# The sample tile beside tile 0, interleaved last tiles, squares summed in pairs and the bias added by VectorE in a streaming encoder layer

**Profiler page.** The page is one execution under the profiler, slowest core; times in us unless marked ns, Lnnn a source line. Parts: engine busy times, 40 slices in busy tenths (PEclk is TensorE's granted clock), DMA queues, the critical chain, the costliest instruction groups (busy, mean ns, idle before and its releaser), DMA issues.

```text
span 6664.3 us, 105331 instructions; the slowest of 8 cores (6602.4 to 6664.3 us)
## 1 busy us (share of the span) xinstructions
PE 6265.2 (94%) x34114; PEld 2854.4 (43%) x34114; DVE 3320.3 (50%) x5236; ACT 1964.5 (29%) x3323; POOL 168.6 (3%) x287
## 2 busy tenths in 40 slices
PE   6888999999999999999999999999999999999787
PEld 2333444444444444444444444444444444444444
DVE  3443555444554555545554455545455465453544
ACT  1212323223232332323332232322323233332322
POOL 1120000000000000000000000000000000000000
PEclk9999999999999999999999999999999999999887
DMA  9998445554454544545455454555445553455766
GB/s 203 209 206 208 130 146 143 149 163 128 136 145 148 157 121 146 146 148 148 127 143 150 150 144 136 141 149 164 129 135 145 148 163 117 144 145 149 204 154 212
DMA packets 544319, 1021.47 MB, mean 153 GB/s; under 512 B 61232, under 2 KB 69552, under 8 KB 543792
## 3 DMA queue, kind: packets, MB, share of 16 engines
q1 hardware_dynamic: 488096, 884.74, 44.8%
q0 software_dynamic: 55696, 130.00, 10.5%
HBM read 986.90 MB, written 88.10 MB: 161 GB/s over the span
## 4 chain that ended last, share of the span: by engine, by line
PE 82%; DMA 12%; DVE 2%; issue 2%; SPq 1%; ACT 0%; another core or an unknown queue 0%; DVEq 0%; POOLq 0%; POOL 0%; ACTq 0%
PE ps L441 79%; PE ps L440 3%; DMA wring<-wall 3%; DMA yT<-h 3%; DMA h<-xT 2%; DMA wring<-wbf 2%; DMA wbf<-wring 2%; SPq L463 1%; DMA Vr<-cv 0%; DVE h L614 0%; DVE hid L633 0%; DVE hid L611 0%; DVE tbuf L575 0%; DVE tbuf L571 0%; DVE um L594 0%
## 5 line engine op out<-in xcount | busy, mean ns | idle before, releaser
L441 PE MATMUL ps<-um,wring 128*128 128x512 bf16 (+1 forms) x19040 | 4151.9, 374 | 145.3 <-DVE um L594 47.6
L441 PEld LDWEIGHTS ps<-um,wring 128*128 128x128 bf16 x19040 | 1796.3, 99 | 2304.3 <-issue 290.5
L441 PE MATMUL ps<-hid,wring 128*128 128x512 bf16 (+1 forms) x7072 | 1545.4, 370 | 41.9 <-DMA wring<-wbf 17.5
L441 PEld LDWEIGHTS ps<-hid,wring 128*128 128x128 bf16 x7072 | 668.1, 99 | 834.7 <-issue 63.8
L628 ACT ACTIVATE tbuf<-ps 128x512 f32<-128x512 f32 (+1 forms) x748 | 429.8, 575 | 1742.5 <-PE ps L441 1614.4
L630 DVE SCALAR_TENSOR_TENSOR tbuf<-tbuf,ps 128x512 f32<-128x512 f32 (+1 forms) x748 | 490.7, 656 | 894.8 <-ACT tbuf L628 883.4
L565 DVE TENSOR_SCALAR tbuf<-ps 128x512 f32<-128x512 f32 (+1 forms) x119 | 79.0, 664 | 1211.1 <-PE ps L441 1210.8
L633 DVE TENSOR_TENSOR hid<-tbuf,ps 128x512 bf16<-128x512 f32 (+1 forms) x748 | 490.3, 657 | 115.9 <-PE ps L441 109.5
L441 PE MATMUL ps<-sq,onesn 128*128 128x512 bf16 (+1 forms) x952 | 331.0, 386 | 176.6 <-ACT sq L588 160.0
L601 ACT ACTIVATE um<-ps 128x512 f32<-128x512 f32 (+1 forms) x272 | 156.5, 575 | 976.1 <-PE ps L441 976.1
L738 ACT ACTIVATE PT<-ps 128x1024 bf16<-128x1024 f32 x310 | 315.4, 1023 | 383.7 <-PE ps L440 371.2
(11 more groups left out here) (85 smaller groups left out, 2844.9 us busy)
## 6 DMA issues: line engine op xcount, KB each, us to landing
wring<-wbf SPq DMA_DIRECT2D x3168, 256.0 KB, 2.8
wring<-wall POOLq DMA_DIRECT2D x198, 256.0 KB, 12.2
wbf<-wring SPq DMA_DIRECT2D x198, 256.0 KB, 10.0
yT<-h POOLq DMA_DIRECT2D x16, 2048.0 KB, 14.5
h<-xT POOLq DMA_DIRECT2D x15, 2048.0 KB, 15.4
pT<-pT POOLq DMA_DIRECT2D x16, 256.0 KB, 5.2
h<-xT SPq DMA_DIRECT2D x1, 2048.0 KB, 33.5
kT<-ckT POOLq DMA_DIRECT2D x4, 512.0 KB, 10.5
```

What stands on the lines that cost most here:

```text
L441: return e.matmul(o, lhsT=l, rhs=r, start=st_, stop=sp_)
```

**Timings so far.**

| what | before |
|---|---|
| median of 3 runs (us) | 6645.84 |
| lowest and highest run (us) | 6643.68, 7401.19 |
| profiled execution, its own time (us) | 6665.82 |
| span of the profiled core 0 (us) | 6664.3 |
| spans of the 8 cores (us) | 6602.4 to 6664.3 |
| mean granted TensorE clock, core 0 | 0.965 |
| TensorE matmul busy (us, share) | 6265.2, 94% |
| weight load busy (us, share) | 2854.4, 43% |
| VectorE busy (us, share) | 3320.3, 50% |
| ScalarE busy (us, share) | 1964.5, 29% |
| moved by DMA (MB, mean GB/s) | 1021.47, 153 |

**Reference program.**

```python
h = x                                                     # (frames, 1024)
h += 0.5 * post1(SwiGLU_1(pre1(h)))                       # hidden width 2816
u  = pre_m(h); z = u @ w_in                               # q|k|v|x_in|B|C|gate_att|gate_conv
A  = attention(q, k, v)       # own chunk of 64 and the 8 before it, bias by clipped distance
Bc = B * causal_depthwise_conv3(C * x_in)
m  = sigmoid(gate_att) * (A @ w_att_out) + sigmoid(gate_conv) * (Bc @ w_conv_out)
h += post_m(m @ w_out)
h += 0.5 * post2(SwiGLU_2(pre2(h)))
h += post_ple(sigmoid(h @ w_ple_gate) * (p @ w_ple_proj))
# pre and post are RMS norms: y = x * rsqrt(mean(x*x) + eps) * g
```

**Modification.** Several edits in one. The sample becomes tile 0.5: it is placed beside tile 0, takes its weights from tile 0's slabs in the ring, and keeps its data in part of a buffer that is otherwise used from tile 2 on. The scheduler orders the last two prompt tiles by TensorE work done, tile 15 being held 60 us of work behind tile 14; low-priority work is ordered by its distance to the next matmul; slabs are loaded in order. Of every four slabs one is not written back in tile 0 but in tile 1, which reads its f32 weights again. The input of tile 0 comes in four pieces. For the norms, ScalarE writes squares in f32, VectorE adds two chunks, and one ones-matmul sums the pair. The bias of a scores block is added in place by VectorE instead of by identity matmuls. Constants and caches are loaded after given steps of tile 0, and the hidden chunks of the SwiGLU are stored in a rotated order.

```diff
+        if tile in self.level and not load:
+            self.spent[tile] = self.spent.get(tile, 0.0) + (dur if eng == "pe" else 0.0)
+            it.prio = (late, min(self.level), self.spent[tile] + self.level[tile])
...
+        for it in reversed(self.items):
+            it.dist = 1e3
+            for s in it.succ:
+                d = 0.0 if s.eng == "pe" and s.prio[0] == 0 else s.dur + s.dist
+                it.dist = min(it.dist, d + (0.0 if s.tile == it.tile else 15.0))
+            if it.prio[0] is True:
+                it.prio = (True, it.dist, it.tile, it.prio[2])
...
+                    if ok and it.load and it.prio[2] != nextld.get(it.tile, 0):
+                        ok = False
                     if ok and it.load:
                         r = lt.index(it.tile)
-                        cap = (7, 6, 1)[min(r, 2)] if it.tile else 12
+                        cap = (7, 6, 1)[min(r, 2)] if it.tile else 9
                         if r == 1 and lt[0] == 0:
-                            cap = 4 if loads[0] < 12 else 2
+                            cap = 5
...
+        if NT > 2:
+            plan.level = {NT - 2: 0.0, NT - 1: 60.0}
...
+                again = s % 4 == 3
+                if tile == 0 or (tile == 1 and again):
                     dma(tile, "pool", lambda e: [e.dma_start(out=dst(), in_=wall[s])],
-                        lambda: "wq%d" % b.idx, (), (b,), nb, 188e3, load=True, seq=s)
-                    dma(tile, "sp", lambda e: [e.dma_start(out=wbf[s], in_=dst())],
-                        lambda: "wb%d" % b.idx, (b,), (("wbf", s),), nb, 321e3)
+                        lambda: "wq%d" % b.idx, (("h0", DC - 1),) if tile == s == 0 else (), (b,), nb, 148e3, load=True, seq=s)
+                    if tile == int(again):
+                        dma(tile, "sp", lambda e: [e.dma_start(out=wbf[s], in_=dst())],
+                            lambda: "wb%d" % b.idx, (b,), (("wbf", s),), nb, 321e3)
...
+        flat2 = hbuf[2][:].rearrange("p c t -> p (c t)")
+        SMF = flat2[:, 512:1728]
+        SM = SMF.bitcast(BF16)
+        VN = flat2[0:16, 1728:2752].bitcast(BF16).rearrange("p (q f) -> p q f", f=512)
+        CK = [kT[:, :, 512:1024], flat2[:, 2752:3776].bitcast(BF16).rearrange("p (c k) -> p c k", k=512)]
+        CV = Vr[:, 4:8, :]
...
+                self.p = "s" if sample else i % 2
+                self.hi = 2 if sample else i % 3
+                self.pi = 1 if sample else i % 2
+                self.h = flat2[:, 0:512].rearrange("p (c t) -> p c t", t=TS) if sample else hbuf[self.hi]
+                self.hn = "hs" if sample else "h%d" % self.hi
...
-                    b = slab(self.i, self.gb // SLAB)
+                    b = slab(int(self.i), self.gb // SLAB)
...
-        def stat(t, st, sq, c):
+        def stat(t, st, c, src, skeys, scale, hold=(), late=False):
+
+            a = Buf("tb")
+            if c % 2 == 0:
+                t.sqa = a
+            op(t.i, "act", tA(t) + 0.03, lambda e: e.activation(
+                out=tbv(a, t.W), in_=src(), func=AF.Square, scale=scale), skeys, (a,), hold=hold, late=late)
+            if c % 2 == 0:
+                return
+            sq, b = Buf("sq"), t.sqa
+            op(t.i, "dve", tD(t), lambda e: e.tensor_tensor(
+                out=sqt[:, sq.idx, 0:t.W], in0=tbv(a, t.W), in1=tbv(b, t.W), op=ALU.add), (a, b), (sq,), late=late)
+
             def mms():
                 return [(bank(st)[:, 0:t.W], (st,), onesn[:], ("onesn",), sqt[:, sq.idx, 0:t.W], (sq,),
-                         c == 0, c == DC - 1, False)]
+                         c == 1, c == DC - 1, False)]
             pe(t.i, t.mm, [mms], ("onesn", sq), (st,), late=-1)
 
         def pre(t, gi, dst, dkey):
             st, rstd = Buf("bk"), Buf("tb")
             for c in range(DC):
-                sq = Buf("sq")
-                op(t.i, "act", tA(t) + 0.03, lambda e, c=c, sq=sq: e.activation(
-                    out=sqt[:, sq.idx, 0:t.W], in_=t.h[:, c, 0:t.W], func=AF.Square), (t.H(c),), (sq,),
-                   hold=(st,), late=True)
-                stat(t, st, sq, c)
+                stat(t, st, c, lambda c=c: t.h[:, c, 0:t.W], (t.H(c),), 1.0, hold=(st,), late=True)
...
         def evac(t, bk, st, m, y, ykeys, sqscale):
-            sq = Buf("sq")
             op(t.i, "act", tA(t), lambda e: e.activation(out=y, in_=bank(bk)[:, 0:t.W], func=AF.Copy), (bk,), ykeys)
-            op(t.i, "act", tA(t), lambda e: e.activation(out=sqt[:, sq.idx, 0:t.W], in_=bank(bk)[:, 0:t.W],
-                                                         func=AF.Square, scale=sqscale), (bk,), (sq,))
-            stat(t, st, sq, m)
+            stat(t, st, m, lambda: bank(bk)[:, 0:t.W], (bk,), sqscale)
...
+        def hx(j):
+            return (j + 16) % FC
...
-                    if biased:
-                        for par in range(2):
-                            lst.append((ps[:, sc.idx + par, :], (("ps", sc.idx + par),), ident[:], ("ident",),
-                                        biasT[:, ii - 3, par * 512:(par + 1) * 512], ("biasT",), True, False, True))
                     for hc in range(4):
                         for par in range(2):
                             lst.append((ps[:, sc.idx + par, hc * 128:(hc + 1) * 128], (("ps", sc.idx + par),),
                                         kT[par * 64:(par + 1) * 64, hc, kcol:kcol + 128], (("kT", gk % 8, hc),),
                                         HD[t.p][par * 64:(par + 1) * 64, hc, qb * 128:(qb + 1) * 128],
-                                        (("HD", t.p, hc, qb),), (not biased) and hc == 0, True, True))
+                                        (("HD", t.p, hc, qb),), hc == 0, True, True))
                     return lst
                 ins = [("kT", gk % 8, hc) for hc in range(4)] + [("HD", t.p, hc, qb) for hc in range(4)]
+                pe(t.i, 0.45, [mms], tuple(ins),
+                   (sc, ("att", t.i)), hold=(PT,))
                 if biased:
-                    ins += ["biasT", "ident"]
-                pe(t.i, 0.45 + (0.44 if biased else 0.0), [mms], tuple(ins),
-                   (sc, ("att", t.i)), hold=(PT,))
+                    op(t.i, "dve", 1.2, lambda e: e.tensor_tensor(
+                        out=ps[:, sc.idx:sc.idx + 2, :], in0=ps[:, sc.idx:sc.idx + 2, :],
+                        in1=biasT[:, ii - 3, :].rearrange("p (a b) -> p a b", a=2), op=ALU.add),
+                       (sc, "biasT"), (sc,))
...
-            dma(t.i, "sp" if t.i == 0 else "pool", lambda e: [e.dma_start(out=t.h[:, :, 0:W], in_=src)],
-                ("hs%d" % (t.i % 3)) if t.i else "hx", (), hk, 1024 * W * 4, 300e3, seq=-1)
+            if t.i == 0:
+                for n in range(4):
+                    dma(0, "sp", lambda e, n=n: [e.dma_start(out=t.h[:, 2 * n:2 * n + 2, :],
+                                                             in_=src[:, 2 * n:2 * n + 2, :])],
+                        "hx%d" % n, (), hk[2 * n:2 * n + 2], 256 * W * 4, 300e3, seq=-1)
...
-            tiles.append(Tile(NT, True))
+            tiles.insert(1, Tile(0.5, True))
...
-                consts_late()
+                consts_late(t.HK(5))
+                if with_sample:
+                    load_k(tiles[1], 0, t.HK(9))
+                    load_v(tiles[1], 0, t.HK(9))
+                    load_k(tiles[1], 1, t.HK(12))
```

More of the change, by code:

```diff
@@ L246, in run @@
         loads = {}
+        nextld = {}
         for it in self.items:
@@ L329, in run @@
                 loads[it.tile] -= 1
+                nextld[it.tile] = it.prio[2] + 1
             done += 1
@@ L426, in op @@
         def op(tile, eng, dur, fn, ins, outs, seq=None, hold=(), late=False):
+            if tile == 0.5:
+                ins = tuple(ins) + ("sample",)
             def emit():
@@ L431, in pe @@
         def pe(tile, dur, parts, ins, outs, hold=(), late=0):
+            own = ("sample",) if tile == 0.5 else ()
             def emit():
@@ L441, in fn @@
                             return e.matmul(o, lhsT=l, rhs=r, start=st_, stop=sp_)
-                        tr.op("pe", fn, reads=flat(lk + rk), writes=flat(ok), inc=(i == n - 1))
-            plan.add(tile, "pe", dur, emit, ins, outs, hold=hold, late=late)
+                        tr.op("pe", fn, reads=flat(lk + rk + own), writes=flat(ok), inc=(i == n - 1))
+            plan.add(tile, "pe", dur, emit, tuple(ins) + own, outs, hold=hold, late=late)
         def dma(tile, queue, fn, sem, ins, outs, nbytes, rate, n=1, issue=None, load=False, seq=None):
+            if tile == 0.5:
+                ins = tuple(ins) + ("sample",)
             def emit():
@@ L501, in aU, with aYU, aYH @@
             def aU(self, c, a=0, b=None):
-                return UM[self.p][:, c, a:self.W if b is None else b]
+                if self.sample:
+                    return SM[:, 1408 + c * TS + a:1408 + c * TS + (TS if b is None else b)]
+                return UM[self.p][:, c, a:T if b is None else b]
             def aM(self, c):
```

(59 more changed lines are left out.)

74 lines of the change are left out of this document (39 added, 35 removed).

**Estimate beforehand.** TensorE was taken to bound the steady part; 180 us from removed matmuls and 105 us from moving the sample, together 285 us off 6645.84 us, gave 6360 us, 8 times in 10 between 6260 and 6470 us.

**Effect.** Run time went down by 3.9%.

| what | before | after |
|---|---|---|
| runs compared (us) | 6643.68, 6645.84 | 6370.06, 6375.23, 6386.68, 6404.54 |
| ratio, 95% interval | | 0.9608 [0.956, 0.9656] |
| profiled execution, its own time (us) | 6665.82 | 6404.54 |
| span of the profiled core (us) | 6664.3 (core 0) | 6403.0 (core 6) |
| spans of the 8 cores (us) | 6602.4 to 6664.3 | 6356.8 to 6403.0 |

The change is faster by 3.9%. In part of the runs the cores of one die show a lower granted clock; those runs are in no comparison here (the plain medians, 6693.12 and 6613.78 us, hold them).

What follows compares the result with a forecast made beforehand.

Steps and rivals of the forecast that it cites:

- the first term: In TensorE's steady part: half the ones-matmuls and all bias identity matmuls leave TensorE, gaining 180 us.
- matmuls that leave TensorE, 180 us: Over all prompt tiles: removed ones- and identity matmuls save 137 us at mean spacing, up to 232 us; 180 us taken.
- the sample fills idle time beside tile 0, net 105 us: Sample and running-out cost about 225 us; beside tile 0 the start grows 60 us, the end keeps 60; net 105 us.
- added VectorE work holds TensorE, 6650 us: Before exponential and norms: VectorE additions hold TensorE 1.2 us at 15 places a tile, 290 us back; within 2% 0.08.

**Why the prediction was right, and where its terms were off.**

The time (6360 us predicted, 6370 to 6405 us measured) came out near partly by luck: two errors of size cancelled, and most of the first term's gain had a cause that the prediction did not name.

**The main cause.** The gain lies in the steady part. A tile takes 379.2 instead of 394.5 us of TensorE, which over all prompt matmuls is 243 of the 264 us between the two profiled cores. It comes from the new order of low-priority work together with 44 matmuls a tile that leave TensorE (sums of squares in pairs, bias on VectorE). With all edits but the order in place, the kernel took as long as before (ratio 1.0018 [0.9962, 1.0073]), and TensorE waited 338 us instead of 39 us for VectorE in 4750 us. With both VectorE edits and the old order the old kernel took 6946 us, about 270 us more than before. The order alone in the old kernel brought it to 6594 us. With the order and both edits the old kernel's tile took 380.5 us between stores, the same as the whole change (198 us over the prompt by the same count). But its whole time was 6554 and 6628 us: it lost time at its start, and other edits of the change bring the rest.

**The step "matmuls that leave TensorE, 180 us".** The steady gain was 243 us, but the prediction's reason for it, that what counts is how much work leaves TensorE, holds only in part. The order alone, with every matmul still in place, took the old kernel's tile from 394.5 to 385.5 us, 142 us over the prompt; 7.1 of these 9.0 us a tile were idle time of TensorE. Both edits on top of it took the tile to 382.1 us, 56 us over the prompt: they removed 6.9 us of busy time a tile, 0.16 us for each of the 44 matmuls, and brought 3.4 us of new waiting. With the old order the pairs alone gained 9.6 us a tile, and pairs and bias together lost 14.4 us. So the shares don't simply add up, and 180 us is no measured price of the work that left. The prediction held the waits for unchanged and gave the order no term.

**The step "the sample fills idle time beside tile 0, net 105 us".** This is the term that was wrong. The start lost 124 us more (60 were allowed), the end 145 us less, net about 20 us. Removed from either kernel, the sample's price came out alike: without it the old kernel took 6557 us on average, 117 us less (19 to 187 us by the interval), and the changed one 6267 us, also 117 us less. TensorE's idle time in the first 1250 us was 146.5 us before, 166.6 us after, and 134.0 us in the changed kernel without the sample: the sample's matmuls did not go into the gaps but beside them. Most of the gaps are waits of the prompt's own matmuls, for their weights (47.1 us in that stretch of the changed kernel) and for their norms (21.9 us for pair sums, 25.0 us for squares); the sample adds waits of its own (9.3 us for its pair sums, 10.4 us for its cached values). The high share of the DMA engines stood beside the gaps, but room on TensorE was not room that the sample could use. Of the 145 us at the end about 100 are the sample's and about 44 the end's own (116 us lost there without the sample before, 72 us after).

**The rival "added VectorE work holds TensorE, 6650 us".** That VectorE holds TensorE is real: without the new order the changed kernel took 6657 to 6735 us, 6688 us in the mean and 304 us more than with it, where the rival had 290 us. That the sizes agree is luck, for the way was another. The rival spread 1.2 us over 15 places a tile, before each norm and at each addition of the bias. Measured between 1250 and 6000 us were 161.5 us of waits for normalised inputs, most of it in ten gaps of 14 us, one a tile, and 176.4 us of waits for pair sums; no wait of TensorE behind a bias addition shows there. The prediction gave all outcomes without a gain 10 in 100 together and did not name what decides between them. It is the order of low-priority work, a few lines in the scheduler that the prediction did not mention. VectorE's busy share (59% after) does not show this: TensorE waits not because VectorE is full but because a 10 us run of instructions that no matmul needs (the older tile's last residual update) stands ahead of the one that it needs. In the trace the step that the needed instruction builds on starts as that run ends, at 3145.7 us, and the needed one 0.6 us later. The Trainium skill, "TensorE: Matmul & The Clock Gate" (section "Architectural detail: the array is 16× 32×32, not 1× 128×128"), says that VectorE's queue is strictly first in, first out. The trace agrees with it.

**Bubbles that repeat.** The gap of 14 us on TensorE comes back from tile to tile in the changed kernel without the order: 13.97 us at 3147 us and 13.96 us one tile later, at 3558 us. With the same buffers and the new order it is gone; the longest wait for that input is 0.3 us. The Trainium skill, "Perfetto Trace Analysis" (section "Optimization Strategy"), says that the same gap repeating can mean too little SBUF or PSUM for the next tile. The measurement shows another cause here, the order in VectorE's queue.

What stays open: which of the remaining edits (loads in order and in smaller numbers, fewer write-backs, rotated hidden chunks, interleaved last tiles) brings the 160 to 207 us by which the whole change beats the old kernel with the three edits, and how much the bias edit is worth. With the bias put back on TensorE the changed kernel took 6426 and 6446 us, 52 us more, yet three of its eight cores ended as soon as with the edit.

**What to carry to other kernels.**

Before work is moved from the bounding engine to one with spare time, look at what stands ahead of it in that engine's queue: the busy share does not tell, the order does. Give off-path work a rank by how soon a matmul needs its result, not by its age; here the same two edits left the old kernel 270 us slower than before without that rank, and some 80 to 100 us faster with it. And idle time at a start is only room for other work if that work is ready in those very gaps: compare idle time with and without it before counting on it.

**What the hardware showed that was not expected.**

The stalls cost twice. In the two kernels with repeated 14 us waits the granted clock of the middle stretch was 0.95 and 0.96, against 0.98 before and 0.99 in the changed kernel, so TensorE spent more of it at the lower of its two levels (1.2 and 2.4 GHz). The middle stretch of the changed kernel without the order, core 1:

```profile
1250.00:6000.00 4750.00, 4399.60 (x22952) 1972.92 (x22951) 2689.27 (x3996) 1400.73 (x2291) 28.14 (x34) 0.96 0.47 139
```

The same 1972 matmuls of a tile were busy for 378.0 us there and for 370.5 us in the change, so besides the waits themselves a tile lost 7.5 us of busy time. How much of that is the clock, and how much the matmuls that follow a wait one by one, is not separated here. The window from 3100 to 3150 us of the old kernel with both edits, which holds the end of a 13.96 us wait and one of 6.12 us, had 0.77, a mix of both levels; the next three of 50 us, without such waits, had 1.00, the upper level alone. A removed matmul gave back 0.16 us of busy time where the order stayed the same, less than the mean spacing of 0.196 us, though the ones-matmuls of before had been busy for 0.345 us each. The addition of the bias in place, 128x1024 f32 in PSUM, took 1.23 us at the median of 24 instances; ScalarE's exponential waited 198.5 us for it between 1250 and 6000 us of the change, but TensorE waited only 17 us for that exponential.
